# Another order of units, a deeper ring and moved table loads in an eight-core hybrid block (short convolution + S5)

## The chip, the cores and the metric

One Trainium2 chip, all 8 cores, one program. The sequence of 512 tokens is shared out: each core gives 64 rows of the output and computes what it needs of the earlier tokens itself; cores exchange nothing. The metric is the device time of the slowest core, in microseconds. TensorE is called PE, VectorE DVE, ScalarE ACT, GpSimd POOL and SyncE SP, as in the profile.

## The reference, cut to what matters

```python
h = rms_norm(x, norm_pre_g)                       # x (1, 512, 2048)
proj = h @ w_in                                   # w_in (2048, 6144)
b_gate, c_gate, v, z_conv = split(proj[..., :4096]); u, z_ssm = split(proj[..., 4096:])
y_conv = b_gate * causal_dwconv(c_gate * v, conv_w, conv_b) * silu(z_conv)
# S5: 64 groups of 16 channels, 64 complex states each, over the whole sequence
lam = exp(dt * (a_re + i a_im));  s_t = lam * s_{t-1} + Bbar u_t
y = gelu(Re(C s_t) + d_skip * u)
y_ssm = y * sigmoid(y @ w_glu + b_glu) * silu(z_ssm)
mix = concat(y_conv, y_ssm)
out = x + rms_norm(mix @ w_out, norm_post_g)
```

## The kernel before, in words

**Units.** All weights come as 136 units of 128 x 1024 fp32 (512 KB), laid out in memory in the order of their use. A unit's index is its place in that order. 16 are `u` units (the columns of the state-space input, four quarters of the channels with four units each); they are multiplied with all 512 tokens, in three float32r products (`w_hi` x high part of h, `w_lo` x high part, `w_hi` x low part), 48 matmuls each. 80 are the conv gates and z (`c`, `v`, `b`, `zc`, `zs`, 16 each) for the core's own 64 tokens, in fp32; `c` and `v` also for the halo of two tokens. 8 are `g` (w_glu), 32 are `out` (w_out). `U_AT` and `G_AT` say at which indices the `u` and `g` units stand, the others fill the rest in order. PE works through the units (`unit`, lines 1016 to 1085), and after some of its steps (a `u` unit has four steps, any other one) it does small jobs from the table `_JOBS`: transposes of the decay tables (`lam`), the carry-in products (`v`), of inputs (`uT`), of chunks of tokens (`turn`, `halo`), the state input (`bu`), the output product (`y`), the padded B (`bT`), and sums. A row of `_JOBS` is the step after which the job stands, its name, which one, and its PSUM slot.

**The weights' queue.** SP issues the loads in order (`load`, line 377). A load waits until the unit that last used its buffer is done. There are `RING` = 9 buffers, and `MORE` = 11 further ones in the place of `hx`, the normalised tokens, which come free as the last quarter's `u` units are done. So unit i waits, until then, for unit i - 9. In the same queue lie the eight pieces of the window `xs` (two of 16 tiles each, at the indices of `X_AT`), and later `x_res` and the two halves of `g_post`, which wait for the last `u` unit.

**ACT** rounds the window (`hx`, line 546), squares it, rounds each `u` unit's weights into `w_hi` (line 561, `HI` = 3 buffers in turn), pads B and C, takes PSUM results out. **DVE** makes the low parts (`w_lo`, line 806; `hx`, line 736), the norms, the parameters of the state space (`q`), mixes C with them (lines 764 to 770, `c_mixed`), and for each quarter r runs `piece (r, 0)` to `piece (r, 7)`: carry-in, scan and state. **POOL** first computes exponentials and turns of the parameters (lines 448 to 470), then waits for the summed squares, then makes for each quarter its tables of powers: `turn`, `lam`, `powers` (lines 478 to 521; the copy at line 512 tells that `lam` is there). The orders of DVE and ACT are written out, `DVE_ORDER` and `ACT_ORDER`; each engine goes through its list and waits where an item is not ready.

B and C come from ACT's own queue, issued as it reaches `round 3` and `round 5`.

The tail: ACT squares and sums each half of the output, PE adds the two row sums, DVE makes the mean, ACT the root, DVE the result.

Of the kernel before, what the change touches and what calls it, by code (L numbers as in the profile page):

```python
# [18 lines left out]
ACT = mybir.ActivationFunctionType  # L19
# [77 lines left out]
def done(i):  # L97
# [13 lines left out]
OUT_BANK = 0  # L111

_JOBS = [
    (19, "bT", 0, 0), (19, "bT", 1, 1), (21, "sums", 0, 0), (22, "bT", 2, 1), (22, "bT", 3, 0), (25, "rows", 0, 1),
    (29, "uT", 0, 0), (38, "halo", 0, 1), (38, "turn", "c", 0), (45, "lam", (0, 0), 2), (45, "lam", (0, 1), 1),
    (45, "lam", (0, 2), 0), (46, "lam", (0, 3), 2), (49, "v", (0, 0), 1), (49, "v", (0, 1), 0), (53, "bu", 0, -1),
    (61, "lam", (1, 0), 0), (61, "lam", (1, 1), 1), (61, "lam", (1, 2), 2), (62, "lam", (1, 3), 0),
    (67, "v", (1, 0), 1), (67, "v", (1, 1), 2), (67, "y", 0, 0), (67, "uT", 1, 3), (67, "halo", 1, 1),
    (67, "turn", "v", 2), (91, "bu", 1, -1), (94, "lam", (2, 0), 0), (94, "lam", (2, 1), 1), (94, "lam", (2, 2), 2),
# [5 lines left out]
]  # L125
JOB_AT, JOBS_AFTER, JOBS_IN = {}, {}, [0] * len(JOB_BANK)
BU_AFTER, BU_DONE = [None] * QUARTERS, {}
for _after, _what, _which, _slot in _JOBS:
# [6 lines left out]
    JOBS_AFTER.setdefault(_after, []).append((_what, _which))  # L135
DVE_ORDER = (
    ("own", 0), ("rest", 0), ("sum", 0), ("lo", 0), ("own", 1), ("rest", 1), ("sum", 1), ("rest", 2), ("own", 2),
    ("sum", 2), ("lo", 1), ("own", 3), ("rest", 3), ("sum", 3), ("rest", 4), ("own", 4), ("rest", 5), ("sum", 4),
    ("lo", 2), ("own", 5), ("sum", 5), ("rest", 6), ("own", 6), ("rest", 7), ("sum", 6), ("own", 7), ("sum", 7),
    ("lo", 3), ("norms", 0), ("zero", 0), ("q", 0), ("lo", 4), ("rows", 0), ("q", 1), ("q", 2), ("q", 3), ("lo", 5),  # L140
    ("lo", 6), ("lo", 7), ("piece", (0, 0)), ("piece", (0, 1)), ("piece", (0, 2)), ("piece", (0, 3)),
    ("piece", (0, 4)), ("piece", (0, 5)), ("piece", (0, 6)), ("piece", (0, 7)), ("lo", 8), ("piece", (1, 0)),
    ("halo", 1), ("piece", (1, 1)), ("piece", (1, 2)), ("lo", 9), ("turn", "v"), ("y", 0), ("lo", 10),
    ("piece", (1, 3)), ("piece", (1, 4)), ("piece", (1, 5)), ("turn", "b"), ("piece", (1, 6)), ("piece", (1, 7)),
    ("y", 1), ("lo", 11), ("turn", "zc"), ("piece", (2, 0)), ("lo", 12), ("piece", (2, 1)), ("piece", (2, 2)),
    ("piece", (2, 3)), ("lo", 13), ("piece", (2, 4)), ("piece", (2, 5)), ("piece", (2, 6)), ("piece", (2, 7)),
    ("lo", 14), ("lo", 15), ("y", 2), ("u", 3), ("piece", (3, 0)), ("turn", "zs"), ("piece", (3, 1)),
    ("piece", (3, 2)), ("piece", (3, 3)), ("piece", (3, 4)), ("piece", (3, 5)), ("piece", (3, 6)),
    ("piece", (3, 7)), ("y", 3), ("gated", 0), ("turn", "g"), ("half", 0),
)  # L150
# [41 lines left out]
def build(nc, window, own, weights, small, b_in, c_in, norm_post_g, out):  # L192
# [37 lines left out]
    gated, n = place("gated", [P, JT, OWN], F32, n)  # L230
# [13 lines left out]
    lam, n = place("lam", [P, 2, QT, P], F32, n)  # L244
    turn = [None] * TURNS_KEPT
# [4 lines left out]
    decay, n = place("decay", [P, QT, OWN], F32, n)  # L250
# [25 lines left out]
    sums = buf("sums", [P, 2, QT, NTILE])  # L276
# [3 lines left out]
    b_nat = buf("b_nat", [P, 2, NQ, H])  # L280
    c_nat = buf("c_nat", [P, 2, NQ, H])
# [9 lines left out]
    stats = buf("stats", [P, 6, 8])  # L291
    fin = buf("fin", [P, 8])
# [13 lines left out]
    y, _ = place("y", [P, JT, OWN], F32, r_y)  # L306
# [219 lines left out]
    def _(act):  # L526
# [155 lines left out]
        for what, which in ACT_ORDER:  # L682
# [600 lines left out]
```

## Time and profile before

| what | us |
|---|---|
| median of 3 runs | 295.88 (295.38 to 296.12) |
| profiled execution: time | 294.93 |
| profiled execution: span of the slowest core (core 3) | 293.1 |
| spans of the 8 cores | 285.9 to 293.1 |
| busy in the span: PE / PE weight loads | 258.2 / 162.4 |
| busy: DVE / ACT / POOL | 162.0 / 85.9 / 152.5 |
| moved by DMA | 78.66 MB, mean 268 GB/s |

The profiled execution's time is 1.83 us above its span: the time also holds what lies around the first and last instruction. The shares are means over stages with different limits. What a stage is bound by is read from its waits: PE's gaps with what ended them, SP's waits for free buffers, and the share of time in which the 16 DMA engines were busy.

### The profile page before, as it was taken

To read this page: it belongs to the slowest core of one execution; us is meant where nothing else is said; L and a number is where in the kernel's file an instruction comes from. 1 tells how busy PE (TensorE), PEld (TensorE's weight loads), DVE (VectorE), ACT (ScalarE), POOL (GpSimd) and SP (SyncE) were. 2 spreads that over 40 slices of the span, in tenths; PEclk is the share of its full clock that TensorE was granted. 3 is DMA by queue.
4 is the path that set the end of the run, shared out by engine and by line. 5 is a ranking of instruction groups with operands and counts; after the bars stand their busy time and mean duration, and the time that the engine had idled before them with its cause. 6 is when DMAs were issued, how large, how long until landed. Compare 5 with 4: busy or idle time off the path is not lost.

```text
span 293.1 us, 5492 instructions; the slowest of 8 cores (285.9 to 293.1 us)
## 1 busy us (share of the span) xinstructions
PE 258.2 (88%) x2168; PEld 162.4 (55%) x2168; DVE 162.0 (55%) x262; ACT 85.9 (29%) x139; POOL 152.5 (52%) x325
## 2 busy tenths in 40 slices
PE   0599995999999999999999897799999998966970
PEld 0195772668484664857673752466879944322310
DVE  0578746499710089919960997304995018961003
ACT  0756449541322020371001302525310024003011
POOL 0588886999989999999989099100000000000000
PEclk9999996899999999999999999999999999999997
DMA  6999999638659827479579999999969999999943
GB/s 151 303 323 326 316 315 348 241 81 280 186 184 287 276 80 247 183 228 334 177 278 290 300 291 309 321 351 300 366 215 298 327 333 298 315 354 327 359 168 73
DMA packets 21962, 78.66 MB, mean 268 GB/s; under 512 B 2608, under 2 KB 2736, under 8 KB 21936
## 3 DMA queue, kind: packets, MB, share of 16 engines
q1 hardware_dynamic: 21360, 77.08, 81.4%
q10 hardware_dynamic: 576, 1.23, 1.3%
q8 instruction: 17, 0.28, 0.4%
q14 instruction: 9, 0.07, 0.1%
HBM read 77.78 MB, written 0.52 MB: 267 GB/s over the span
## 4 chain that ended last, share of the span: by engine, by line
PE 63%; DMA 21%; DVE 8%; ACT 4%; issue 1%; SPq 1%; DVEq 0%; ACTq 0%
DMA w_raw<-weights 15%; PE psum L1029 12%; PE psum L1046 10%; PE psum L1047 9%; PE psum L1048 9%; PE psum L1075 8%; DMA xs<-window 7%; PE psum L1079 4%; PE psum L1175 3%; PE psum L1163 3%; DVE w_lo L806 1%; ACT w_hi L561 1%; PE psum L1140 1%; DVE prod L850 1%; DVE halves L852 1%
## 5 line engine op out<-in xcount | busy, mean ns | idle before, releaser
L1046 PE MATMUL psum<-w_hi,hx 128*128 128x256 f32 x256 | 75.4, 294 | 4.1 <-DVE w_lo L806 4.1
L1047 PE MATMUL psum<-w_lo,hx 128*128 128x256 f32 x256 | 73.3, 286 | 0.0
L1048 PE MATMUL psum<-w_hi,hx 128*128 128x256 f32 x256 | 73.3, 286 | 0.0
L1046 PEld LDWEIGHTS psum<-w_hi,hx 128*128 128x128 f32 x256 | 50.0, 195 | 13.9 <-DVE w_lo L806 9.5
L1075 PE MATMUL psum<-w_raw,h_own 128*32 128x512 f32 x256 | 44.0, 635 | 10.0 <-DMA w_raw<-weights 10.0
L1047 PEld LDWEIGHTS psum<-w_lo,hx 128*128 128x128 f32 x256 | 50.1, 196 | 0.0
L1048 PEld LDWEIGHTS psum<-w_hi,hx 128*128 128x128 f32 x256 | 50.0, 195 | 0.0
L806 DVE TENSOR_TENSOR w_lo<-w_raw,w_hi 128x1024 fp32r<-128x1024 f32 x16 | 20.9, 1310 | 48.8 <-ACT w_hi L561 48.6
L1029 PE MATMUL psum<-w_raw,h_own 128*64 128x512 f32 x192 | 43.8, 598 | 0.0
L1079 PE MATMUL psum<-w_raw,h_halo 128*32 128x512 f32 x128 | 33.0, 624 | 0.0
L561 ACT ACTIVATE w_hi<-w_raw 128x1024 fp32r<-128x1024 f32 x16 | 16.9, 1058 | 36.5 <-DMA w_raw<-weights 34.6
L850 DVE TENSOR_TENSOR prod<-v_sb,b_nat 128x512 f32<-128x512 f32 x16 | 16.2, 1055 | 19.9 <-ACT v_sb L634 18.3
L1029 PEld LDWEIGHTS psum<-w_raw,h_own 128*64 128x64 f32 x192 | 12.7, 136 | 23.5 <-issue 21.7
L1075 PEld LDWEIGHTS psum<-w_raw,h_own 128*32 128x32 f32 x256 | 9.2, 112 | 23.1 <-issue 12.2
L1029 PE MATMUL psum<-w_raw,mix_low 128*64 128x512 f32 x64 | 15.0, 601 | 3.0 <-DVE mix_low L953 2.3
L626 ACT ACTIVATE lam_t<-psum 128x512 f32<-128x512 f32 x16 | 8.6, 597 | 29.5 <-PE psum L1163 29.4
L1029 PE MATMUL psum<-w_raw,mix_top 128*64 128x512 f32 x64 | 14.5, 595 | 0.7 <-DVE u_own L732 0.7
L1079 PEld LDWEIGHTS psum<-w_raw,h_halo 128*32 128x32 f32 x128 | 7.9, 116 | 13.0 <-issue 13.0
L736 DVE SCALAR_TENSOR_TENSOR hx<-xs,par,hx 128x512 fp32r<-128x512 f32 x16 | 11.4, 754 | 6.5 <-ACT hx L546 6.5
L425 POOL TENSOR_SCALAR prep<-prep 128x32 f32<-128x32 f32 x27 | 13.5, 500 | 2.3
L418 POOL TENSOR_TENSOR turn<-turn 128x16 f32<-128x16 f32 (+5 forms) x24 | 14.3, 597 | 0.0
L419 POOL TENSOR_TENSOR cross<-turn 128x16 f32<-128x16 f32 (+5 forms) x24 | 13.6, 567 | 0.0
(183 smaller groups left out, 384.8 us busy)
## 6 DMA issues: line engine op xcount, KB each, us to landing
w_raw<-weights SPq DMA_DIRECT2D x136, 512.0 KB, 9.9
xs<-window SPq DMA_DIRECT2D x8, 512.0 KB, 16.7
b_nat<-b_in ACTq DMA_DIRECT2D x1, 512.0 KB, 9.8
c_nat<-c_in ACTq DMA_DIRECT2D x1, 512.0 KB, 9.8
x_res<-own SPq DMA_DIRECT2D x1, 512.0 KB, 16.3
g_post<-norm_post_g SPq DMA_DIRECT2D x2, 256.0 KB, 15.6
result<-x_res SPq DMA_DIRECT2D x4, 128.0 KB, 2.3
par<-small ACTq DMA_DIRECT2D x1, 171.0 KB, 9.0
```

Source lines behind the costliest of these rows:

```text
L418: tt(dst, src, on_both(by[:, 0, :], m), mult)
L419: link(tt(cross[:, :, :, 0:m], src, on_both(by[:, 1, :], m), mult))
L425: return pool.tensor_scalar(out_, in_, s1, None, op0)
L561: act.activation(w_hi[n % HI][:, :], w_raw[BUFFER[i]][:, :], ACT.Copy).then_inc(w_hi_ready, 1)
L806: tt(w_lo[BUFFER[i]][:, :], w_raw[BUFFER[i]][:, :], w_hi[n % HI][:, :].bitcast(F32), sub).then_inc(w_lo_ready, 1)
L850: ins = tt(prod[:, :, :, half, :], v_sb[:, half, :, :, :], by, mult)
L1029: ins = pe.matmul(psum[h * OWN:(h + 1) * OWN, bank, :], left, raw[:, h * N:(h + 1) * N], start=first, stop=last)
L1046: pe.matmul(dst, hx[:, k, 0, ts_], hi[:, cs], start=k == 0 and t % 2 == 0, stop=False)
L1047: pe.matmul(dst, hx[:, k, 0, ts_], lo[:, cs], start=False, stop=False)
L1048: ins = pe.matmul(dst, hx[:, k, 1, ts_], hi[:, cs], start=False, stop=last and t % 2 == 1)
L1075: pe.matmul(psum[at:at + QTOK, bank, :], h_own[:, k, q * QTOK:(q + 1) * QTOK], raw[:, h * N:(h + 1) * N], start=k == 0, stop=k == KT - 1)
L1079: ins = pe.matmul(psum[at:at + QTOK, HALO_BANK[n], :], h_halo[:, k, :], raw[:, h * N:(h + 1) * N], start=k < 2, stop=k >= KT - 2)
```

## The change

1. B and C are loaded in SP's queue, B behind unit 7 and C behind unit 16, and no more from ACT's.
2. `RING` is 10 and `HI` 2: one weight buffer more, one `w_hi` buffer less.
3. Another order: `U_AT`, `G_AT`, `X_AT`, `RES_AT`, all jobs, and the orders of DVE and ACT. The g units stand together at 107 to 114.
4. The tail: ACT computes a root of other data (into a column that nothing reads) before it waits for the last unit, so that the table of the root is loaded there. DVE makes the mean first and `gained(1)` behind it.

```diff
-U_AT = (1, 5, 8, 13, 18, 23, 31, 38, 47, 52, 63, 77, 88, 92, 93, 94)
-G_AT = (103, 104, 105, 106, 107, 108, 116, 117)
+U_AT = (1, 6, 8, 13, 20, 23, 30, 38, 44, 51, 64, 76, 87, 89, 90, 92)
+G_AT = (107, 108, 109, 110, 111, 112, 113, 114)
-RING, MORE, HI = 9, 11, 3
-RES_AT = N_TOP + 18
+RING, MORE, HI = 10, 11, 2
+RES_AT = N_TOP + 14
-X_AT = {0: 0, 1: 2, 2: 2, 3: 6, 4: 7, 5: 7, 6: 10, 7: 11}
-B_LOAD_AT = 3
+X_AT = {0: 0, 1: 2, 2: 3, 3: 6, 4: 7, 5: 7, 6: 10, 7: 13}
+TABLES_AT = (7, 16)
...
-    (94, "lam", (2, 3), 3), (94, "turn", "b", 0), (105, "y", 1, 1), (109, "turn", "zc", 2), (119, "v", (2, 0), 3),
+    (74, "lam", (2, 0), 3), (74, "lam", (2, 1), 2), (75, "lam", (2, 2), 3), (75, "lam", (2, 3), 2),
...
@@ sync
             load(i)
+            if i == TABLES_AT[0]:
+                sp.dma_start(b_nat[:, :, :, :], b_in).then_inc(b_loaded, 16)
+            if i == TABLES_AT[1]:
+                sp.dma_start(c_nat[:, :, :, :], c_in).then_inc(c_loaded, 16)
@@ scalar, h_rounded
             act.wait_ge(x_in[g], 16)
-            if g == B_LOAD_AT:
-                act.dma_start(b_nat[:, :, :, :], b_in).then_inc(b_loaded, 16)
-            if g == B_LOAD_AT + 2:
-                act.dma_start(c_nat[:, :, :, :], c_in).then_inc(c_loaded, 16)
@@ scalar, end
+        act.activation(fin[:, 3:4], stats[:, 1, 0:1], ACT.Sqrt)
         act.wait_ge(units_done, UNITS)
@@ vector, end
-        dve.wait_ge(z_squared, 2)
-        link(gained(1))
         mean, root, inv, x_ = (fin[:, c:c + 1] for c in (4, 5, 6, 7))
         dve.wait_ge(rows_summed, 1)
         link(dve.tensor_reduce(mean, psum[:, JOB_BANK[2], 0:2], AXES.X, add))
         ts(mean, mean, 1.0 / D, mult, EPS, add).then_inc(out_mean, 1)
+        dve.wait_ge(z_squared, 2)
+        gained(1)
```

PE, the transposes of the third decay table (`lam`, quarter 2). Before, in the middle of unit 63, a `u` unit:

```order
L1048 MATMUL psum<-w_hi_68,hx 128x256
L1163 MATMUL psum<-par,lam 128x128 x16
L1146 MATMUL psum<-par,tokens_146 128x128 x4
L1046 MATMUL psum<-w_hi_68,hx 128x256
L1047 MATMUL psum<-w_lo_58,hx 128x256
```

Now, around unit 47 (its matmuls read `w_raw_56`; `b` units before and behind it, and the `u` unit 51 from the last row on):

```order
L1030 MATMUL psum<-w_raw_54,h_own 64x512 x2
L1030 MATMUL psum<-w_raw_55,h_own 64x512 x2
L1030 MATMUL psum<-w_raw_56,h_own 64x512 x2
L1164 MATMUL psum<-par,lam 128x128 x8
L1030 MATMUL psum<-w_raw_57,h_own 64x512 x2
L1164 MATMUL psum<-par,lam 128x128 x8
L1030 MATMUL psum<-w_raw_58,h_own 64x512 x2
L1030 MATMUL psum<-w_raw_49,h_own 64x512 x2
L1047 MATMUL psum<-w_hi_70,hx 128x256
```

The sixteen transposes moved from behind unit 63's second step to behind the units 47 and 48, ahead of a `u` unit.

ACT, the sines of the parameters (`angles`, written to `per_state`) and the first `b_pad`. Before:

```order
L546 ACTIVATE hx<-xs,par 128x512 x4
L534 ACT_TABLE_LOAD
L534 ACTIVATE per_state<-per_state 128x32
L535 ACTIVATE per_state<-per_state 128x32
L553 ACTIVATE squares_120<-xs 128x512
L553 ACTIVATE squares_121<-xs 128x512
L654 ACTIVATE b_pad<-b_nat,par 128x32x16 x2
```

Now:

```order
L546 ACTIVATE hx<-xs,par 128x512 x2
L538 ACT_TABLE_LOAD
L538 ACTIVATE per_state<-per_state 128x32
L539 ACTIVATE per_state<-per_state 128x32
L654 ACTIVATE b_pad<-b_nat,par 128x32x16 x2
L561 ACTIVATE w_hi_69<-w_raw_57 128x1024
L553 ACTIVATE squares_121<-xs 128x512
L553 ACTIVATE squares_122<-xs 128x512
```

Before, the sines and `b_pad` stood behind the last two window pieces (the x4 is their rounding) and behind the third `u` unit's `w_hi`; now they stand behind the sixth piece, ahead of that `w_hi` and of the last two pieces.

DVE, the last rows:

```order
L958 TENSOR_TENSOR z_gained<-psum,g_post 128x512
L994 TENSOR_REDUCE fin<-psum 128x1
L734 TENSOR_SCALAR fin<-fin 128x1
L958 TENSOR_TENSOR z_gained<-psum,g_post 128x512
L1000 RECIPROCAL fin<-fin 128x1
L737 SCALAR_TENSOR_TENSOR fin<-fin 128x1
```

Before, both `z_gained` stood ahead of the reduce; now the second one stands between the mean and the reciprocal.

## Rows read from the trace of the kernel before

**Rows 1.** PE timeline: start, duration, instruction, count, idle time before and its releaser

```profile
47.61 1.94 PE L1140 MATMUL psum<-par,b_pad 128*128 128x128 f32 x8 [3.35 <-ACT b_pad L654]
...
246.58 1.12 PE L1101 MATMUL psum<-u_turned,b_all 32*128 32x64 f32 x32 [0.74 <-DVE z_gate L947]
...
260.75 0.69 PE L1184 MATMUL psum<-state,c_all 128*32 128x64 f32 x32 [1.74 <-DVE state L736]
...
262.46 1.94 PE L1029 MATMUL psum<-w_raw,y 128*64 128x512 f32 x8 [1.02 <-ACT y L708]
...
268.96 10.69 PE L1029 MATMUL psum<-w_raw,mix_low 128*64 128x512 f32 x48 [2.26 <-DVE mix_low L953]
```

**Rows 2.** Chain of waits near the end: start, duration, what

```profile
267.16 16.39 DMA w_raw<-weights
```

**Rows 3.** Windows: stretch, length, busy of PE, PEld, DVE, ACT, POOL, clock, DMA share, GB/s

```profile
151.60:156.70 5.10, 5.10 (x25) 1.77 (x26) 0.00 (x0) 0.55 (x1) 4.71 (x13) 1.00 0.70 209
156.70:205.00 48.30, 42.82 (x368) 26.35 (x366) 24.90 (x27) 14.97 (x26) 20.09 (x32) 1.00 0.97 308
...
214.10:220.00 5.90, 5.90 (x39) 3.95 (x40) 5.76 (x10) 1.06 (x1) 0.00 (x0) 1.00 0.77 218
220.00:280.00 60.00, 53.37 (x439) 30.45 (x440) 25.56 (x44) 9.43 (x16) 0.00 (x0) 1.00 1.00 329
```

**Rows 4.** SP timeline: issue of unit 61 and of unit 97

```profile
151.69 0.33 SPq L377 DMA_DIRECT2D w_raw<-weights  x1
...
214.09 0.33 SPq L377 DMA_DIRECT2D w_raw<-weights  x1
```

**Rows 5.** Cores: span and mean granted clock

```profile
core 6: 292.2 us, clock 0.975
```

**Rows 6.** SP timeline of core 6: issue of unit 61

```profile
149.21 0.33 SPq L377 DMA_DIRECT2D w_raw<-weights  x1
```

**Rows 7.** POOL timeline: turns known, preparation's end, first table begun, third table complete

```profile
31.75 0.57 POOL L426 TENSOR_SCALAR per_state<-per_state 128x32 f32<-128x32 f32 x1
...
48.22 0.25 POOL L470 TENSOR_TENSOR lam<-per_state 128x32 f32<-128x32 f32 x1
50.59 0.11 POOL L482 MEMSET turn<- 128x8 f32 x1 [2.12 <-DVE square_sum L786]
...
143.59 0.21 POOL L512 COPY powers<-lam 128x16 f32<-128x16 f32 x1
```

**Rows 8.** ACT timeline: a pair of `b_pad` copies

```profile
46.15 1.32 ACT L654 ACTIVATE b_pad<-b_nat,par 128x512 f32<-128x512 f32 x2
```

**Rows 9.** Windows of the halves and of the early clock loss

```profile
47.50:54.00 6.50, 6.39 (x32) 2.55 (x32) 3.22 (x6) 5.57 (x8) 3.98 (x18) 0.56 0.84 304
...
151.60:214.10 62.50, 57.02 (x481) 35.45 (x482) 33.76 (x43) 18.01 (x28) 24.80 (x44) 1.00 0.95 305
214.10:283.60 69.50, 62.36 (x487) 34.84 (x487) 31.32 (x53) 10.48 (x17) 0.00 (x0) 1.00 0.95 311
```

**Rows 10.** PE timeline: the four units behind unit 47; the transposes of the third table

```profile
142.06 3.65 PE L1029 MATMUL psum<-w_raw,h_own 128*64 128x512 f32 x16
...
165.97 1.91 PE L1163 MATMUL psum<-par,lam 128*128 128x128 f32 x16
```

**Rows 11.** POOL timeline of core 6: third table complete; first table begun

```profile
141.95 1.23 POOL L512 COPY powers<-lam 128x16 f32<-128x16 f32 x1
...
49.57 0.11 POOL L482 MEMSET turn<- 128x8 f32 x1 [2.53 <-DVE square_sum L786]
```

**Rows 12.** ACT and DVE timeline of the tail

```profile
285.43 1.28 ACT L719 ACT_TABLE_LOAD   x1
285.44 0.69 DVE L957 TENSOR_TENSOR z_gained<-psum,g_post 128x512 f32<-128x512 f32 x1 [7.87 <-ACT z_scratch L679]
...
286.72 0.20 ACT L719 ACTIVATE fin<-fin 128x1 f32<-128x1 f32 x1
286.96 0.16 DVE L999 RECIPROCAL fin<-fin 128x1 f32<-128x1 f32 x1 [0.44 <-ACT fin L719]
```

More of the change, by code:

```diff
@@ L113 @@
 _JOBS = [
[L114 to L119, printed above, removed]
[5 rows of a table removed]
+    (18, "bT", 0, 0), (18, "bT", 1, 1), (21, "sums", 0, 0), (21, "bT", 2, 1), (22, "bT", 3, 0), (24, "rows", 0, 1),
+    (28, "uT", 0, 0), (33, "halo", 0, 1), (33, "turn", "c", 0), (38, "lam", (0, 0), 2), (38, "lam", (0, 1), 1),
+    (38, "lam", (0, 2), 0), (39, "lam", (0, 3), 2), (41, "v", (0, 0), 1), (41, "v", (0, 1), 0), (44, "bu", 0, -1),
+    (54, "lam", (1, 0), 0), (54, "lam", (1, 1), 1), (54, "lam", (1, 2), 2), (55, "lam", (1, 3), 0), (59, "y", 0, 1),
+    (66, "v", (1, 0), 2), (66, "v", (1, 1), 0), (66, "uT", 1, 3), (66, "halo", 1, 2), (66, "turn", "v", 0),
+    (74, "lam", (2, 0), 3), (74, "lam", (2, 1), 2), (75, "lam", (2, 2), 3), (75, "lam", (2, 3), 2),
[5 rows of a table added]
 ]
@@ L137 @@
     ("own", 0), ("rest", 0), ("sum", 0), ("lo", 0), ("own", 1), ("rest", 1), ("sum", 1), ("rest", 2), ("own", 2),
[L138 to L141, printed above, removed]
+    ("sum", 2), ("own", 3), ("rest", 3), ("sum", 3), ("lo", 1), ("own", 4), ("rest", 4), ("rest", 5), ("sum", 4),
@@ L142 @@
+    ("own", 5), ("lo", 2), ("sum", 5), ("own", 6), ("rest", 6), ("sum", 6), ("own", 7), ("rest", 7), ("sum", 7),
+    ("lo", 3), ("q", 0), ("norms", 0), ("zero", 0), ("q", 1), ("rows", 0), ("q", 2), ("lo", 4), ("q", 3), ("lo", 5),
+    ("lo", 6), ("piece", (0, 0)), ("piece", (0, 1)), ("piece", (0, 2)), ("piece", (0, 3)), ("lo", 7),
     ("piece", (0, 4)), ("piece", (0, 5)), ("piece", (0, 6)), ("piece", (0, 7)), ("lo", 8), ("piece", (1, 0)),
-    ("halo", 1), ("piece", (1, 1)), ("piece", (1, 2)), ("lo", 9), ("turn", "v"), ("y", 0), ("lo", 10),
@@ L144 @@
[L144 to L148, printed above, removed]
@@ L149 @@
-    ("piece", (3, 7)), ("y", 3), ("gated", 0), ("turn", "g"), ("half", 0),
+    ("piece", (1, 1)), ("halo", 1), ("lo", 9), ("piece", (1, 2)), ("turn", "v"), ("y", 0), ("piece", (1, 3)),
+    ("piece", (1, 4)), ("piece", (1, 5)), ("lo", 10), ("piece", (1, 6)), ("turn", "b"), ("piece", (1, 7)), ("y", 1),
+    ("lo", 11), ("turn", "zc"), ("piece", (2, 0)), ("lo", 12), ("piece", (2, 1)), ("lo", 13), ("piece", (2, 2)),
+    ("piece", (2, 3)), ("piece", (2, 4)), ("piece", (2, 5)), ("lo", 14), ("piece", (2, 6)), ("piece", (2, 7)),
@@ L150 @@
+    ("lo", 15), ("y", 2), ("u", 3), ("piece", (3, 0)), ("turn", "zs"), ("piece", (3, 1)), ("piece", (3, 2)),
+    ("piece", (3, 3)), ("piece", (3, 4)), ("piece", (3, 5)), ("piece", (3, 6)), ("piece", (3, 7)), ("y", 3),
+    ("gated", 0), ("turn", "g"), ("half", 0),
 )
 ACT_ORDER = (
-    ("round", 0), ("square", 0), ("hi", 0), ("round", 1), ("square", 1), ("round", 2), ("square", 2), ("hi", 1),
-    ("round", 3), ("square", 3), ("round", 4), ("round", 5), ("square", 4), ("hi", 2), ("square", 5), ("round", 6),
@@ L154 @@
-    ("round", 7), ("angles", 0), ("square", 6), ("pad", 0), ("square", 7), ("hi", 3), ("bT", 0), ("bT", 1),
-    ("pad", 1), ("root", 0), ("bT", 2), ("bT", 3), ("hi", 4), ("u", 0), ("decay", 0), ("hi", 5), ("uT", 0),
+    ("round", 0), ("square", 0), ("hi", 0), ("round", 1), ("square", 1), ("round", 2), ("square", 2), ("round", 3),
+    ("square", 3), ("hi", 1), ("round", 4), ("square", 4), ("round", 5), ("angles", 0), ("pad", 0), ("hi", 2),
+    ("square", 5), ("round", 6), ("square", 6), ("round", 7), ("square", 7), ("hi", 3), ("bT", 0), ("bT", 1),
@@ L156 @@
+    ("pad", 1), ("bT", 2), ("root", 0), ("bT", 3), ("decay", 0), ("hi", 4), ("u", 0), ("hi", 5), ("uT", 0),
     ("cpad", 0), ("chunk", 0), ("halo", 0), ("turn", "c"), ("hi", 6), ("lam", (0, 0)), ("lam", (0, 1)),
-    ("lam", (0, 2)), ("lam", (0, 3)), ("hi", 7), ("v", (0, 0)), ("v", (0, 1)), ("lam", (1, 0)), ("lam", (1, 1)),
-    ("lam", (1, 2)), ("u", 1), ("lam", (1, 3)), ("chunk", 1), ("hi", 8), ("decay", 1), ("v", (1, 0)), ("v", (1, 1)),
-    ("uT", 1), ("hi", 9), ("chunk", 2), ("hi", 10), ("lam", (2, 0)), ("lam", (2, 1)), ("lam", (2, 2)),
@@ L160 @@
-    ("lam", (2, 3)), ("decay", 2), ("cpad", 1), ("chunk", 3), ("hi", 11), ("turn", "zc"), ("u", 2), ("v", (2, 0)),
+    ("lam", (0, 2)), ("lam", (0, 3)), ("v", (0, 0)), ("v", (0, 1)), ("hi", 7), ("lam", (1, 0)), ("lam", (1, 1)),
+    ("lam", (1, 2)), ("lam", (1, 3)), ("hi", 8), ("decay", 1), ("u", 1), ("chunk", 1), ("v", (1, 0)), ("v", (1, 1)),
+    ("uT", 1), ("hi", 9), ("lam", (2, 0)), ("lam", (2, 1)), ("lam", (2, 2)), ("lam", (2, 3)), ("chunk", 2),
+    ("hi", 10), ("decay", 2), ("cpad", 1), ("hi", 11), ("chunk", 3), ("turn", "zc"), ("u", 2), ("v", (2, 0)),
```

9 rows, old and new, of the table _JOBS are left out of this document.

## The prediction

> **What bounds the kernel now.** I read the PE timeline for its gaps first. Until its first work at 10 us and after its last unit PE can do little. Between them its gaps are a wait for padded B tables, 3.35 us at 47.6, and in the last 50 us four waits on the chain of the last quarter: 0.74, 1.74, 1.02 and 2.26 us [rows 1]. So PE is not far from full, yet the chain of waits ends on a transfer: the last weight unit is issued at 267.16 and lands 16.39 us later, at 283.55, and the last four matmuls wait for it [rows 2]. Then I read the stages by windows, for the transfers. In the long windows from 156.7 us on the 16 DMA engines are 97 to 100% busy, but not in one, 214.1 to 220.0 us, with 77% and 218 GB/s [rows 3]. That window follows a `u` unit: SyncE could not issue unit 97 before unit 88 was done, at 214.09 [rows 4]. The same happened at 151.69 (unit 61, gated by unit 52) [rows 4], and the 5.1 us behind it ran at 209 GB/s [rows 3].
>
> The kernel thus has two halves. Up to the `u` unit that ends at about 151.6, PE or what PE waits for sets the pace and the transfers wait for buffers. From there on (call that moment **T**) 77 transfers of 0.524 MB remain (units 61 to 135, `x_res`, two `g_post` halves that count as one, less what is cut at the edges: 40.4 MB), and they set the end: T + 131.9 us on this core. Whatever the change does before T counts only as far as T moves. Core 6 is the second slowest, 292.2 us [rows 5]. Its T is 2.5 us earlier, 149.21 [rows 6], but its transfers are slower.
>
> **Before T.** B now travels in the weights' queue behind unit 7, and C behind unit 16. The bytes are the same, 1 MB of 78.7, so the sum gets nothing from it directly. On ScalarE `pad 0` stands ahead of the last two window pieces, so the 3.35 us wait for `b_pad` [rows 1] goes. What is late next: ScalarE now waits in `angles` for GpSimd's `turns`, done at 32.3 us [rows 7], and the third `u` unit's `w_hi` is queued behind it and behind `b_pad`. I estimate about 1 us for that, from the row of 1.32 us for its two copies [rows 8]. The clock was at half for most of 47.5 to 54.0 (mean 0.56 [rows 9]). Without the long gap this may go too: (1 − 0.56) x 6.5 = 2.9 us. Together up to 5 us for PE on this core, nothing on one without the gap.
>
> But PE then runs into `chunk 0`, the halo and the first `turn`. They are queued on ScalarE behind `cpad 0`, which needs the mixed C, which VectorE finishes. PE now wants the halo at unit 20 and not at unit 23. With `q 0` ahead of the norms, where VectorE idled, C should be mixed some us sooner, but the three units between are 7 us of PE, so I expect a wait of 1 to 3 us. Most of the early gain ends there.
>
> The gate that decides is GpSimd's. It makes four tables in a row, and the third one is complete at 143.80 (143.59 + 0.21) [rows 7]. Before, its transposes ran inside unit 63, at 165.97 [rows 10], with 22 us to spare. Now eight stand behind unit 47 and eight behind unit 48. Unit 47 was done when the row at 142.06 begins [rows 10], so a PE that is earlier must wait. GpSimd has no other gap until then than 2.12 us before 50.59, when it waits for the summed squares although its own preparation ended at 48.47 [rows 7]. The change takes `angles` and `pad 0` out from between the last window piece and its squares. The piece has one more transfer ahead, some 1.7 us, and the squares should still be summed by 48. So the tables come 2.1 us earlier: third table at 141.7. VectorE's pieces of quarter 0 now run beside table 1, before beside table 2. I take the slowdown as moved, not changed. Bounds: 0 and 4 us earlier.
>
> From there to T: sixteen transposes 1.91, three short units 3 x 0.91 (16 matmuls, four units, took 3.65), one `u` unit 6.0 (145.64 to 151.69) [rows 4, 10]: 10.6 us. **T = 152.3** instead of 151.7 on core 3. On core 6 the table was complete at 143.18 and GpSimd waited 2.53 us [rows 6, 11]: T = 143.2 − 2.2 + 10.6 = 151.6, later than its 149.2 by 2.4 us. The unit that waits at T is 61 in both versions, as the ring grew by one and the `u` unit moved up by one.
>
> **After T.** The first 5 us at 209 GB/s stay. At the end of unit 87 the queue waits for unit 97 as before, but now the transfers should be behind: PE has lost three waits, and at about 1.65 us a transfer unit 93 is landing then, with 3 more in the queue, 5 to 6 us of work. So the window at 218 GB/s fills up: 5.9 x (1 − 218/320) = 1.9 us, with 320 GB/s as the mean of the two long windows (308 and 329, weighted by their lengths [rows 3]). That is a gain on every core. Two upper buffers for `w_hi` instead of three: each is needed again two `u` units later, and even at 89 and 90 a short unit or a whole `u` unit lies between; I cost it at nothing, covered by 6 us of matmuls. Without that cover the copy and the subtraction for one unit would stand open.
>
> PE's own path: busy 57.0 + 62.4 from 151.6 to 283.6 [rows 9], plus the last unit 1.1, plus one short unit more 0.9, less the transposes now ahead of T 1.9, plus the waits 0.74 + 1.74 + 1.02 and what two short units leave of 2.26, 0.4 [rows 1]: T + 123.4. The transfers end at T + 130.0 and PE 1.1 behind. PE is not the bound, and the waits it loses there are hidden.
>
> **The tail.** The square root's table takes 1.28 us at 285.43 and is free at 286.71. But VectorE's `gained(1)` starts at 285.44, the mean comes after it, and only 286.96 starts the reciprocal [rows 12]. Now the mean comes first and `gained(1)` behind it, still ahead of the reciprocal: 285.8 + two small steps + 0.69 is about 286.8. I take 0.15 us. A later row of the table load cannot give more, since VectorE is the cover. The Trainium skill ("ScalarE: Activation LUTs", What ACT_TABLE_LOAD costs) counts 2.66 us for a switch, of it 1.38 for a drain; by that the tail would lose up to 2.7 us. The trace has the activation 0.01 us behind the load.
>
> **Sum**, against the profiled execution (294.93 us, 1.83 more than its span; the median shown is 295.88, 0.95 above it). Core 3: 293.1 + 0.6 − 1.9 − 0.15 = 291.65. Core 6: 292.2 + 2.4 − 1.9 − 0.15 = 292.55, now the slowest. Time 292.55 + 1.83 = 294.4, on the median's scale **295.3 us**, 0.2% below the median. About 0.3%, 0.9 us, is what a measurement of this kernel can tell from no change.
>
> **Rivals.**
> 1. *Slower: PE waits for the third table at unit 47.* If the tables are not earlier than before (143.8), T is 154.4, and a gap of 2 us or more at this place may halve the clock as it did behind the gap of 3.35 us; for half as long as there, 1.5 more. Core 6: + 5.2 to 6.7 − 2.05: 297.2 to 298.7 in time on the profile's scale, 298.2 to 299.7 on the median's. For it: no slack is left where 22 us were. Against: GpSimd's measured gap of 2.12 us. It decides from a third table later than about 142 us. Chance 0.28.
> 2. *Faster: the transfers speed up.* If everything after T + 5.1 runs at 329 GB/s, the best long window [rows 3], the 39.3 MB take 119.5 us, T + 124.6, level with PE's path and 5.4 us less than the forecast's T + 130.0: 290 us; halfway 292.6. For it: more is queued at a time. Against: the window 156.7 to 205.0 had a busy queue and 308 GB/s. Also here: the early clock loss hits the slowest core only, and T becomes alike on all cores. Chance 0.22. The skill's rule points this way and further: the Trainium skill ("HBM Reference", its table of facts) gives a core about 358 GB/s when its neighbour streams as well, by which transfers would take 110 us and PE's 123.4 would be the end. No long window here shows it.
> 3. The forecast, transfers at the old rates and T set by the third table: 0.5. It spreads over 293.5 to 297, as each us of T is one of time.
>
> **Numbers.** Range 291.0 to 299.0: it leaves out the best of rival 2 and the worst of rival 1. The forecast's own range is 293.5 to 297. Faster by over 0.3% (under 295.0): 0.22 from rival 2 and 0.18 of the forecast, 0.40. Within 0.3%: 0.28. Slower: 0.28 of rival 1 and 0.04 of the forecast, 0.32.
>
> **What would show it.** Right: no PE gap at `b_pad`; a gap of 0 to 3 us before the halo's matmuls; one of up to 2 us before the transposes behind unit 47, ended by GpSimd; SyncE's unit 61 issued at 151.5 to 152.5 on all cores; no window below 290 GB/s from 157 to 280; the last weight landing 129 to 131 us after that issue. Wrong: a third table before 140 or after 143 us, PE waiting for nothing at unit 47 and T under 150, or last matmuls that do not wait for a transfer.

## The result and the profile after

The changed kernel takes **300.49 us** (median of 6 runs), the kernel before 296.37 beside it: 1.016 times as long, 95% interval 1.0126 to 1.0194. It is slower, and outside the predicted range of 291 to 299. The profiled execution took 300.55 us, 1.75 more than its span.

The cores, with span and mean granted clock (before, the slowest were core 3 with 293.1 and core 6 with 292.2 us [rows 5]):

```profile
core 0: 298.3 us, clock 0.959
...
core 2: 298.8 us, clock 0.968
core 3: 294.8 us, clock 0.967
...
core 6: 292.2 us, clock 0.978
core 7: 297.9 us, clock 0.957
```

The chain of waits of core 2 ends as before [rows 2], 6 us later: on a transfer, then the last four matmuls.

```profile
271.48 17.97 DMA w_raw<-weights
289.50 1.10 PE psum L1030 x4
```

SyncE's issue of unit 61 (T), on core 2 and on core 3. Before, core 3 had 151.69 and core 6 149.21 [rows 4, 6].

```profile
158.79 0.33 SPq L377 DMA_DIRECT2D w_raw<-weights  x1
...
156.25 0.33 SPq L377 DMA_DIRECT2D w_raw<-weights  x1
```

T is 153.0 to 159.7 us on the eight cores, 156.7 on their mean; before it was 148.1 to 151.7, mean 149.7. The last weight unit lands at a mean of 286.7 us, before 280.4. From T to the last landing it is 130.0 us after and 130.8 before, again on the mean. So the time was lost ahead of T, some 7 us.

PE's gaps show the places. Core 2, PE timeline: in the bracket is the idle time ahead and what ended it.

```profile
28.16 0.58 PE L1047 MATMUL psum<-w_hi,hx 128*128 128x256 f32 x1 [4.36 <-DVE w_lo L807]
...
70.35 0.39 PE L1047 MATMUL psum<-w_hi,hx 128*128 128x256 f32 x1 [1.25 <-DVE w_lo L807]
...
76.39 1.03 PE L1152 MATMUL psum<-par,halo_c 128*128 128x4 f32 x8 [2.90 <-ACT halo_c L591]
```

Core 3 has 0.94 us at the first place and none at the halo, but waits for the second table; core 6 is the only one that waits for the third:

```profile
110.75 2.28 PE L1164 MATMUL psum<-par,lam 128*128 128x128 f32 x12 [3.74 <-POOL powers L516]
...
142.09 1.06 PE L1164 MATMUL psum<-par,lam 128*128 128x128 f32 x8 [1.30 <-POOL powers L516]
```

Seven of the cores are of two kinds: 0, 2 and 7 wait 2.9 us for the halo, at 75 to 76 us; 1, 3, 4 and 5 wait 3.7 to 4.6 us for the second table, at 110 us. Core 6 has neither wait beyond 0.5 us. The gap of 3.35 us at `b_pad` [rows 1] is gone everywhere.

Windows of core 2 (columns as in [rows 3]): the stretch of the wait for unit 6, the stretch behind the halo wait, the one behind unit 97's issue (77% and 218 GB/s before [rows 3]) and the rest to the last transfers:

```profile
27.10:33.90 6.80, 5.74 (x27) 5.74 (x28) 5.79 (x12) 6.77 (x12) 5.96 (x12) 0.50 1.00 325
75.00:82.00 7.00, 5.61 (x36) 5.64 (x36) 0.44 (x1) 2.60 (x6) 6.07 (x33) 0.76 0.01 2
216.80:222.80 6.00, 6.00 (x46) 5.06 (x45) 5.86 (x8) 1.06 (x1) 0.00 (x0) 1.00 0.88 244
222.80:282.00 59.20, 54.78 (x443) 30.14 (x441) 26.55 (x47) 11.86 (x19) 0.00 (x0) 1.00 1.01 326
```

At the first two places the granted clock falls to its lower level (1.2 GHz of 2.4): for the whole 6.8 us of the first window, and for some 3.4 us of the second one's 7. In the second window nothing is transferred (2 GB/s): all buffers hold weights that PE has not reached, the last of them landed at 75.1 us, and SyncE's next issue is at 82.3.

For all versions below I split T in the same way, from the profile of each of the eight cores: the end of unit 13 (by then all versions have done the same units and jobs), PE's idle time from there to T, what the clock took (length times one less the mean granted clock), and what is left, PE's **work**. The work is the median of the eight cores, the other columns are their means.

| version | end of unit 13 | work | gaps | clock | T | last landing | ratio to before (95%) |
|---|---|---|---|---|---|---|---|
| before | 59.0 | 89.9 | 0.7 | 0.0 | 149.7 | 280.4 | 1 |
| changed | 58.2 | 92.8 | 3.8 | 1.9 | 156.7 | 286.7 | 1.016 |
| changed, again (e11) | 58.3 | 92.4 | 3.8 | 2.3 | 156.9 | 287.6 | 1.016 (1.009 to 1.023) |
| unit 5 (e1) | 59.3 | 92.5 | 3.5 | 2.8 | 158.1 | 288.8 | 1.016 (1.011 to 1.021) |
| rows of 4 and 2 (e2) | 59.8 | 89.7 | 5.0 | 3.6 | 158.1 | 289.5 | 1.016 (1.013 to 1.019) |
| halo ahead (e4) | 60.1 | 92.9 | 1.2 | 0.2 | 154.4 | 287.5 | 1.004 (1.000 to 1.009) |
| + second table in unit 38 (e8) | 60.0 | 89.9 | 3.8 | 1.3 | 154.7 | 287.5 | 1.008 (1.005 to 1.011) |
| + third table behind T (e9) | 59.2 | 87.4 | 0.9 | 0.5 | 147.9 | 279.6 | **0.987** (0.985 to 0.990) |
| third table alone (e10) | 59.4 | 90.5 | 3.3 | 2.1 | 155.2 | 283.8 | 1.010 (1.006 to 1.015) |
| order of before (e3) | 57.9 | 89.9 | 1.1 | 0.0 | 148.9 | 279.0 | **0.983** (0.978 to 0.987) |
| before + tail (e5) | 59.5 | 89.9 | 0.9 | 0.0 | 150.3 | 284.1 | 0.997 (0.992 to 1.003) |
| before + tables (e6) | 58.3 | 89.9 | 0.9 | 0.0 | 149.2 | 282.3 | 0.995 (0.990 to 0.999) |
| before + buffers (e7) | 60.3 | 89.9 | 0.7 | 0.0 | 150.9 | 280.9 | no ratio |

(T is the issue that waits for the tenth `u` unit, unit 61, in e3 and e7 unit 62. Compare times between rows of one chip only: e1 to e4, e5 to e8, e9 to e11. In all executions of e7, and beside e12, which is not in the table, in all of the kernel before, some cores ran at a clock near 0.9 or below, so there I give no ratio and take times only from a die, cores 0 to 3 or 4 to 7, that kept its clock.)

The 7 us are thus 2.9 of work, 3.1 of gaps and 1.9 of clock, less 0.8 that unit 13 ended sooner. Idle time inside a stretch of low clock is counted in both columns, so the work comes out up to 1 us low where the clock took much: in e8 it is 89.8 to 90.0 us on the cores that kept their clock and 88.8 to 89.2 on the three others.

### The profile page after: what moved, and what is told of

Read it like the earlier page. It is cut to its first block, busy times and chain, and to the rows that moved or that the text cites. A ratio compares the mean times of both kernels' runs of the same rounds, so it can differ in the third digit from the quotient of the medians.

```text
span 298.8 us, 5491 instructions; the slowest of 8 cores (292.2 to 298.8 us)
## 1 busy us (share of the span) xinstructions
PE 264.4 (88%) x2168; PEld 164.6 (55%) x2168; DVE 154.9 (52%) x262; ACT 85.7 (29%) x140; POOL 155.4 (52%) x325
## 4 chain that ended last, share of the span: by engine, by line
PE 61%; DMA 17%; DVE 14%; ACT 3%; SPq 2%; issue 2%; DVEq 0%; ACTq 0%
PE psum L1030 12%; DMA w_raw<-weights 11%; PE psum L1047 10%; PE psum L1048 9%; PE psum L1049 9%; PE psum L1076 6%; DMA xs<-window 6%; PE psum L1080 4%; PE psum L1164 3%; PE psum L1176 3%; DVE w_lo L807 2%; SPq L377 1%; PE psum L1102 1%; DVE c_tmp L766 1%; DVE prod L851 1%
## 5 line engine op out<-in xcount | busy, mean ns | idle before, releaser
L1047 PE MATMUL psum<-w_hi,hx 128*128 128x256 f32 x256 | 77.7, 303 | 9.1 <-DVE w_lo L807 9.1
L1048 PE MATMUL psum<-w_lo,hx 128*128 128x256 f32 x256 | 75.2, 294 | 0.0
L1049 PE MATMUL psum<-w_hi,hx 128*128 128x256 f32 x256 | 75.0, 293 | 0.0
L1047 PEld LDWEIGHTS psum<-w_hi,hx 128*128 128x128 f32 x256 | 52.0, 203 | 22.1 <-DVE w_lo L807 14.4
L1048 PEld LDWEIGHTS psum<-w_lo,hx 128*128 128x128 f32 x256 | 52.1, 203 | 0.0
L1049 PEld LDWEIGHTS psum<-w_hi,hx 128*128 128x128 f32 x256 | 51.9, 203 | 0.0
L1076 PE MATMUL psum<-w_raw,h_own 128*32 128x512 f32 x256 | 39.9, 613 | 8.0 <-DMA w_raw<-weights 8.0
L1030 PE MATMUL psum<-w_raw,h_own 128*64 128x512 f32 x192 | 44.7, 601 | 0.0
L1080 PE MATMUL psum<-w_raw,h_halo 128*32 128x512 f32 x128 | 32.2, 607 | 0.0
L851 DVE TENSOR_TENSOR prod<-v_sb,b_nat 128x512 f32<-128x512 f32 x16 | 13.3, 871 | 32.9 <-ACT v_sb L634 32.9
L546 ACT ACTIVATE hx<-xs,par 128x512 fp32r<-128x512 f32 x16 | 10.7, 714 | 13.5 <-DMA xs<-window 13.4
L422 POOL TENSOR_TENSOR turn<-turn 128x16 f32<-128x16 f32 (+5 forms) x24 | 13.2, 551 | 0.0
```

Of the source, the lines that this page charges most:

```text
L422: tt(dst, src, on_both(by[:, 0, :], m), mult)
L851: ins = tt(prod[:, :, :, half, :], v_sb[:, half, :, :, :], by, mult)
L1030: ins = pe.matmul(psum[h * OWN:(h + 1) * OWN, bank, :], left, raw[:, h * N:(h + 1) * N], start=first, stop=last)
L1047: pe.matmul(dst, hx[:, k, 0, ts_], hi[:, cs], start=k == 0 and t % 2 == 0, stop=False)
L1048: pe.matmul(dst, hx[:, k, 0, ts_], lo[:, cs], start=False, stop=False)
L1049: ins = pe.matmul(dst, hx[:, k, 1, ts_], hi[:, cs], start=False, stop=last and t % 2 == 1)
```

## Experiments

**e3: the order alone.** Unit order, jobs, window pieces and both engines' step lists of before; buffers, tables and tail of the change.

```diff
-U_AT = (1, 6, 8, 13, 20, 23, 30, 38, 44, 51, 64, 76, 87, 89, 90, 92)
+U_AT = (1, 5, 8, 13, 18, 23, 31, 38, 47, 52, 63, 77, 88, 92, 93, 94)
...
```

> The order of units, jobs, window pieces, VectorE and ScalarE steps of the kernel before, with the changed kernel's ten weight and two upper buffers, B and C in SyncE's queue behind units 7 and 16, and the new tail. Theory A (the order alone lost the time): T as before, 148 to 151.7 us, nothing over 1 us from the buffers; time 295.5 to 297, on the level of the kernel before. Rival C (C landing at 50 us instead of 38, or w_hi waiting for its second buffer, or more weights in flight, is what costs): T 3 us or more later than before, or T to last landing over 133 us; time 299 or more.

Measured: 0.983, faster than both kernels (from two executions, and more than theory A expected); T 148.9, the only gap over 0.4 us between unit 13 and T is one of 0.9 to 1.5 us at 142, on seven cores. The loss is in the order, and larger than the comparison of the two kernels shows: 1.016 against 0.983, some 10 us. The other three edits bring 5 us, of which the forecast had 2 behind T.

**e5, e6, e7: the three other edits one by one on the kernel before.**

```diff
-RING, MORE, HI = 9, 11, 3
+RING, MORE, HI = 10, 11, 2
```

> The kernel before with the new tail alone (the root's table loaded ahead of the last unit, the mean ahead of gained(1)). Theory A (VectorE covers the load): from the last landing to the end 0.15 us less, time the same within 0.2 us. Rival (the early root's table load drains or delays ScalarE's last square sum): time longer by 1 us or more.

> The kernel before with B and C loaded in SyncE's queue behind units 7 and 16 and nothing else. Theory A (two transfers ahead of window pieces 6 and 7 go, the pieces land sooner, the row squares and tables start sooner): the wait for b_pad at 46 us, 1.0 to 3.35 us before, falls to under 2 us on all cores, the half clock behind it goes, C lands at 50 us instead of 38 and is still there when VectorE wants it; time 1 to 3 us less than before. Rival (order of 1 MB changes nothing in a full queue): gaps at 35 and 46 us sum to the same, time the same within 0.5 us.

> The kernel before with ten weight and two upper buffers instead of nine and three. Theory A (one unit more in flight, each gated load issued one unit sooner): unit 60 lands 1 to 2 us sooner, the stall at unit 97 starts a unit later, the last unit lands 1.5 to 3 us sooner, time 1.5 to 3 us less. Rival (w_hi of one unit waits for the unit two before, at 92, 93, 94): PE gaps of 2 us or more at these units and time the same or up to 2 us more.

Measured: the tail's time from the start of the small matmuls that add the row sums to that of the reciprocal is 1.19 us on every core instead of 1.49, so 0.30 us, too little for its ratio to show. The tables: −0.55%, 1.6 us; the sum of PE's gaps hardly changes (the one at `b_pad` shrinks to 0 to 1.7 us, the one at unit 8 grows, up to 3.7), but the halved clock behind `b_pad` goes: the mean clock from 45 to 60 us is 1.00 on every core, where four cores had 0.77 to 0.89. Behind the gap at unit 8 it is halved on five cores, where it was on the other four, so part of the loss moved there. The buffers: such a die took 290.4 us per core on the mean, one of the kernel before on the same chip 294.3, so about 3.8 us. It comes behind T: T to the last landing is 129.9 us (128.7 on the six cores that kept their clock), with the tail alone 133.8 on the same chip. About 1.65 us of that, one transfer, is there at T already, as T is unit 62's issue and not unit 61's. Where the rest arises is open: in core 0's window 150 to 205 us the transfers ran at 309 GB/s, with the tail alone at 286, but the kernel before has 315 there with its nine buffers, on another chip. PE's waits for a `u` unit's weights did not grow (up to 1.1 us at 185 us, with the tail alone up to 2.3 at 189), so two upper buffers cost nothing. 0.3 + 1.6 + 3.8 = 5.7 us agrees with e3's 5.2, whose interval is 3.9 to 6.5.

**e1: the new wait at the second u unit.** It is unit 5 again, and its `w_hi` and `w_lo` go ahead of window piece 3.

```diff
-U_AT = (1, 6, 8,
+U_AT = (1, 5, 8,
```

> The changed kernel with its second u unit at 5 again, and w_hi and w_lo of it ahead of the third window piece's work. T is the issue of weight unit 61; in the changed kernel it is 153.0 to 159.7 us, before it was 148.1 to 151.7. Theory A (PE's own path up to T is what became longer, and a first wait is handed on): the wait of 3.5 to 4.5 us on w_lo at 28 us falls under 1 us and with it the half clock behind it; on cores 0, 2 and 7 the row norms and VectorE's q steps start some 2 us earlier, C is mixed by 68 instead of 73 to 74 us, the halo wait of 2.9 us goes, and T falls to about 155.5 there; the wait for the second table on the other cores stays or grows. Time 297 to 298.5, against 300.5. Theory B (PE makes up for the wait later, T is set by GpSimd's tables): T stays within 1 us and the time at 300.

Measured: nothing gained, and theory A's first half fell. The gap at 28 us went, but unit 8 now waited 1.8 to 4.2 us at 37 us. Unit 13 ends at 59.3 instead of 58.2 us. It looks as if PE is bound until there by the arrival of weights and window (the DMA share was 1.00 in the window of the wait for unit 6), so that it makes no difference where it waits; no run tests that.

**e2: rows of units.** PE reaches the end of a row of `c` or `v` units sooner per unit when their number is even. Before, on core 6, units 14 to 17 and the first `uT`; then after, units 14 to 16 and the `uT`:

```profile
58.38 1.04 PE L1075 MATMUL psum<-w_raw,h_own 128*32 128x512 f32 x8
...
63.68 0.33 PE L1156 MATMUL psum<-par,u_own 64*128 64x64 f32 x2
```

```profile
57.89 1.06 PE L1076 MATMUL psum<-w_raw,h_own 128*32 128x512 f32 x8
...
62.31 0.34 PE L1157 MATMUL psum<-par,u_own 64*128 64x64 f32 x2
```

Four units in 5.30 us, 1.33 each; three in 4.42, 1.47 each. The halo's matmuls of an even `k` write the lower 64 rows of their bank, those of an odd `k` the upper 64. It may be that one unit's run beside the next one's, and that a unit left over finds no partner; that is a guess from line 1079's places and the durations, and no run shows it.

```diff
-    (28, "uT", 0, 0), ... (44, "bu", 0, -1),
-    (54, "lam", (1, 0), 0), (54, "lam", (1, 1), 1), (54, "lam", (1, 2), 2), (55, "lam", (1, 3), 0)
+    (29, "uT", 0, 0), ... (45, "bu", 0, -1),
+    (55, "lam", (1, 0), 0), (55, "lam", (1, 1), 1), (55, "lam", (1, 2), 2), (57, "lam", (1, 3), 0)
```

> The changed kernel with uT 0 and bu 0 one unit later, and the second table's transposes at two other seams, so that c and v units stand in rows of 4 and 2 between other work instead of 3 and 3. Theory A (a row of c or v units costs 1.91, 2.80, 4.49, 5.37 us for 1, 2, 3, 4 of them, as the trace has it, so an odd row costs 0.4 us more on PE): from the end of unit 13 to T PE needs 3 x 0.8 = 2.4 us less work; where no table gates it, on cores 0, 2 and 7, T is 2.4 us earlier, on the others half of that since the wait for the second table grows; time 298.2. Rival (the difference is how the profile models ends, all short units cost the same): T within 0.3 us, time 300.5.

Measured: the work fell from 92.8 to 89.7 us, and between cores with the same loss of clock (1.7 us) from 92.8 to 90.6, near the 2.4 expected. T did not fall at all (158.1): unit 13 ended 1.6 us later, and gaps and clock grew by 2.9 us. PE came sooner to the halo and to the second table and waited longer there. The cost is real on PE's path, and paid only where nothing else waits.

**e4: the halo ahead of `cpad 0`.**

```diff
-    ("cpad", 0), ("chunk", 0), ("halo", 0), ("turn", "c"), ("hi", 6)
+    ("chunk", 0), ("halo", 0), ("turn", "c"), ("cpad", 0), ("hi", 6)
```

> The changed kernel with chunk 0, halo 0 and the first turn ahead of cpad 0 on ScalarE, so they do not wait for the mixed C. Theory A: the halo wait of 2.9 us at 75 us on cores 0, 2 and 7 goes, with the half clock behind it (1.5 to 3.4 us), T falls by 4 to 6 us there, to 154 to 155; the cores 1, 3, 4, 5 keep theirs at 155 to 156.5 since they wait for the second table; the slowest core becomes one of those: time 297. Theory B (tables gate all): the wait moves to the first table's or the second table's transposes and T falls by less than 2 us: time 299.

Measured: no wait for the halo on any core, in core 2's window 75 to 82 us clock 1.00 and 149 GB/s instead of 0.76 and 2; T 2.3 us earlier on the mean though unit 13 ends 1.9 later, ratio 1.004. Cores 0 and 1 now wait 1.3 to 1.6 us for the third table, core 5 waits 3.9 for the second one, and the other five wait for no table: there T is set by PE's own path. Cores 2 and 3 wait 0.9 and 1.3 us at 72 us for `w_lo`, which VectorE makes behind the mixed C. One swap on ScalarE gives back three quarters of the loss against the kernel before.

**e8, e9, e10: the tables' transposes.** e8 is e4 with `uT 0` and `bu 0` a unit later, and the second table's transposes inside unit 38; e9 also has the third table's inside unit 64; e10 is the changed kernel with that last edit alone.

```diff
-    (74, "lam", (2, 0), 3), (74, "lam", (2, 1), 2), (75, "lam", (2, 2), 3), (75, "lam", (2, 3), 2),
+    (95, "lam", (2, 0), 0), (95, "lam", (2, 1), 1), (95, "lam", (2, 2), 2), (95, "lam", (2, 3), 3),
```

> The changed kernel with chunk 0, halo 0 and the first turn ahead of cpad 0, uT 0 and bu 0 one unit later, and the second table's transposes back inside unit 38, y 0 behind v 1. Theory A: the wait of 3.7 to 4.6 us for the second table on cores 1, 3, 4, 5 goes, the halo wait of 2.9 us goes, two odd rows of units become even ones (2 x 0.8 us); PE then reaches unit 47 before the third table (141 to 142 us) and waits there; T is 152 to 153 on all cores, and the time 1.0 to 1.5 us under the version with the halo alone ahead (300.7 on this comparison's scale, where the kernel before has 298.6). Theory B (T is set by PE's work, tables do not gate): T falls to about 149 to 150 and the time by 5 us.

> The version with halo ahead, uT 0 and bu 0 a unit later and the second table's transposes inside unit 38, and now the third table's transposes back inside unit 64, behind T (slots 0 to 3). T is the issue of weight unit 61. Theory A (T was end of unit 13, plus PE's work, plus the waits for tables; 89.9 us of work with the sixteen transposes, 3.8 us of gaps and 1.3 us of clock on the mean of the cores): the transposes' 1.9 to 2.2 us and the wait for the third table leave, T falls from a mean of 154.7 to 149 to 150 us, the last weight lands near T + 130.5, and the time is 4 to 5 us less than with the transposes ahead: ratio to the kernel before 0.99 to 0.995. Rival (what is ahead of T comes back behind it: the fourth table starts later, or the transfers after T are slower): T falls, but from T to the last landing it takes 134 us or more, ratio 1.0 or over.

> The changed kernel with only the third table's transposes moved back inside unit 64. Theory A: on the cores 0, 2 and 7 of the changed kernel's profile no table was waited for at unit 47, so only the 2.0 us of transposes leave PE's path: T falls from a mean of 156.7 to 154.5 us, the time by 2 us against the changed kernel on the same chip. Rival (my prediction's picture, in which the third table sets T): T falls to 150 or less and the time by 5 us or more.

Measured in e8: the second table is waited for nowhere, and the time won is spent at unit 47. Core 0's PE timeline:

```profile
143.17 1.09 PE L1164 MATMUL psum<-par,lam 128*128 128x128 f32 x4 [4.75 <-POOL powers L516]
```

The waits there are 1.9 to 4.8 us on six cores and T is 153.0 to 156.6, no sooner than in e4: on these six the prediction's picture holds, the third table (141.9 to 143.5) sets T. On the other two, cores 3 and 7, PE arrives later than the table: core 3 waited 3.8 us for `w_lo` at 73 us, at a halved clock. The expected 1.0 to 1.5 us were not gained. In e9 this lock opens: work 87.4, gaps 0.9, T 147.9, ratio 0.987, 8 to 9 us under the changed kernel beside it. T fell 1 to 2 us more than expected, and about 1 us of it came back behind T (131.7 us to the last landing). e10 gives 0.6% (T 155.2, expected 154.5), less than its interval and e11's can tell apart: alone it takes only the transposes' work away.

**e11: the changed kernel beside e9 and e10.**

> The changed kernel itself, on the chip of the two versions above. Theory A and rival alike: T at a mean of 156 to 158 us, ratio to the kernel before 1.013 to 1.019.

Measured: as in the table. But now four cores (0, 1, 2, 7) wait for the second table and four do not: which core is of which kind changes from one execution to the next.

**e12: why the second table is late.** VectorE waits for it before piece 4 of quarter 0.

```diff
             elif piece == 4:
+                if r == 0:
+                    dve.wait_ge(tables_ready, 2)
```

> The changed kernel in which VectorE waits for GpSimd's second table before piece 4 of quarter 0. Theory A (the two engines slow each other: where pieces 4 to 7 run beside the end of the second table it is complete at 110 to 111 us instead of 105 to 106): the second table is complete by 107 us on every core, the PE wait of 3.7 to 5.5 us for its transposes at 110 us and the half clock behind it go, y 0 at 122 us still finds its state, and T falls by 2 to 3 us on these cores, to 153 to 154, while the cores that waited for the halo keep 157 to 160. Since those are the slowest in most executions the time falls by less than 1 us. Rival (the second table is late for another reason, its own start or the first table): it stays at 110 us on those cores and PE's wait with it.

Measured: the second table is complete at 105.5 to 108.2 us on all cores, and no core waits for it. The five cores without a halo wait over 2 us have T at 152.4 to 155.8, the three others 157.6 to 160.5. Four of the five now wait 1.3 to 1.9 us for the third table. The same small operations of GpSimd, first core 2 of the changed kernel (VectorE in short operations of 128x64 and less), then its core 3 (VectorE in pieces 4 to 7, with operations of 128x512):

```profile
104.32 0.25 POOL L511 TENSOR_TENSOR jump_x<-jump 128x8 f32<-128x8 f32 x1
104.65 0.20 POOL L513 TENSOR_TENSOR jump<-jump,jump_x 128x8 f32<-128x8 f32 x1
...
107.52 1.17 POOL L511 TENSOR_TENSOR jump_x<-jump 128x8 f32<-128x8 f32 x1
108.76 1.04 POOL L513 TENSOR_TENSOR jump<-jump,jump_x 128x8 f32<-128x8 f32 x1
```

And core 3 of e12, where VectorE makes a `w_lo` (128x1024) until 105.48 us and is then held back, idle, until the table is complete:

```profile
104.35 1.18 POOL L511 TENSOR_TENSOR jump_x<-jump 128x8 f32<-128x8 f32 x1
105.61 0.20 POOL L513 TENSOR_TENSOR jump<-jump,jump_x 128x8 f32<-128x8 f32 x1
```

It works the other way round too, and as I read the rows that makes the halo late; no run changes this side. VectorE timeline of the changed kernel, core 2, then core 3: the copy of the row sums, products of C, and the last step of its mixing.

```profile
52.85 0.17 DVE L827 COPY stats<-psum 128x8 f32<-128x8 f32 x1 [2.75 <-PE psum L1124]
...
61.66 0.68 DVE L765 TENSOR_TENSOR c_tmp<-c_nat,per_state 128x512 f32<-128x512 f32 x1
62.27 2.87 DVE L766 TENSOR_TENSOR c_tmp<-c_nat,per_state 128x512 f32<-128x512 f32 x1
...
73.62 0.68 DVE L771 TENSOR_TENSOR c_nat<-c_nat,c_tmp 128x512 f32<-128x512 f32 x1
```

```profile
51.68 0.17 DVE L827 COPY stats<-psum 128x8 f32<-128x8 f32 x1
...
58.26 0.93 DVE L766 TENSOR_TENSOR c_tmp<-c_nat,per_state 128x512 f32<-128x512 f32 x1
...
64.47 1.18 DVE L771 TENSOR_TENSOR c_nat<-c_nat,c_tmp 128x512 f32<-128x512 f32 x1
```

On core 2 the row sums were copied 1.2 us later and the product of line 766 began 4.0 us later. It then fell beside GpSimd's operations on 128x1024 for the first table (one of them, 61.76 to 64.59 us) and took 2.87 us, where the product ahead of it took 0.68, and C was mixed 8.7 us later (74.3 against 65.65). With C late the halo waits (e4 shows that it hangs on C); with C early quarter 0 starts sooner and its pieces fall on the end of the second table, which then is late. In the changed kernel's profile the four cores with C mixed by 65.7 us have the second table at 109.6 to 110.8, core 6 with 68.5 has it at 107.7, and those with 72.8 to 74.3 at 104.6 to 106.6. By this reading that is why seven cores have one wait or the other. The Trainium skill ("SBUF — State Buffer", Who interferes with whom) says that a VectorE operation with two inputs in SBUF contends with a GpSimd one that reads SBUF. These rows agree, with up to 4.2 times for one product and 5 times for a small operation.

## The prediction, step by step

- **The two halves, and that the end is T plus the transfers: held.** T + 130.0 was forecast, 130.0 was measured on the mean (128.8 to 131.8). That the size fits is in part luck: the forecast was core 3's 131.9 less 1.9, and core 3 came to 128.8, while the mean of all cores was 130.8 before and gained only 0.8.
- **The failed step: "The gate that decides is GpSimd's".** The third table came near where I put it or sooner (137.9 to 141.9 us, forecast 141.0 to 141.7), but seven cores got to it later than it was complete. I reckoned T as table + 10.6 us and never added up PE's own way to unit 47; with the wait for `b_pad` gone I took PE for early. T was 156.7 us on the mean instead of 151.6 to 152.3; on core 3 it was 156.25. On core 6, the only one that waited there, the sum was right: 10.95 us from the end of its wait to T.
- **The term left out in it: PE's work on that way.** 2.9 us more from unit 13 to T. The third table's sixteen transposes are 2.5 of it (work of e8 less e9: a row's 1.91 [rows 10], the rest not taken apart), rows of three instead of four and two about 2.4 (e2); one short unit fewer takes off 0.9. The remaining −1.1 I did not take apart. The transposes were in the 10.6 us, the rows of three nowhere: I gave a unit one price wherever it stands.
- **"VectorE's pieces of quarter 0 now run beside table 1, before beside table 2. I take the slowdown as moved, not changed": wrong.** It made the second table late, which has transposes at unit 33 waiting, 3.7 to 4.6 us and a halved clock on four cores. I had looked only at the third table's end.
- **The halo, "a wait of 1 to 3 us": right in size** (2.9 us on three cores, 0.5 on one), but I counted no clock for it, and on cores 0, 2 and 7 the halved clock around it took 1.7 to 3.4 us more.
- **The early gain: right on core 3**, where unit 13 ended at 58.0 instead of 61.8 us. The "about 1 us" at the third `u` unit came at the second one, with 0.9 to 4.5 us, and on cores 0, 2 and 7 with a halved clock: there unit 13 ended 0.3 to 1.9 us later than before, and the mean gained 0.8 us.
- **The stall at unit 97, "fills up": half.** On core 3 the window behind its issue has 334 GB/s, on core 2 244. So on the mean 0.8 us was gained behind T, not 1.9.
- **HI = 2 at nothing: right** (e7). **The buffers as such: under-sized.** I gave the ring only that stall, 1.9 us; alone on the kernel before it brings about 3.8. **The tail: 0.30 us instead of 0.15**, and ScalarE's switch of tables ahead of the last unit cost nothing, as the trace said. **The tables in the queue:** 1.6 us alone, where I saw only the slowest core's gap.
- **Rival 1 came nearest to the time (298.2 to 299.7, measured 300.5) but had not the cause**: its condition, a third table after 142 us, was not met. Its picture, PE waiting at unit 47, became true on most cores only in e8, once the other waits were gone. Of rival 2, 329 GB/s throughout, nothing was seen: 311 GB/s in core 2's window 157 to 205 us.

## What to carry to other kernels

When an order of work moves, add up the way of every engine that meets at the gate, the units between included; a gate that comes sooner is worth nothing to an engine that arrives later. Take each edit of a bundle alone before judging it: here 10 us lost and 5 us gained stood under one number. And an engine that shares memory access with another has no fixed durations: here a start that shifted by 1.2 us ended 8.7 us later, and two cores with the same program then waited at different places.

## What was not expected of the hardware

- A VectorE product on 128x512 took 0.68 us beside GpSimd's operations of 8 elements per partition and 2.87 us beside one of 1024; GpSimd's operations of 8 elements took 0.20 us, and 1.17 beside VectorE's of 512.
- `c` and `v` units cost 1.33 us in a row of four and 1.47 in a row of three.
- The tail's last stretch is the same to 0.02 us on every core and in every version (1.19 to 1.21 us with the new order, 1.49 to 1.50 with the old one), while cores of one program differ by up to 8.4 us in T (e10).

The version to keep is the order of before with the other edits (e3, 0.983), or the new order with the three repairs (e9, 0.987); their intervals overlap, and they ran on different chips.
